# A gather of expert rows: row numbers that VectorE moved between quarters go through TensorE and ScalarE, and gelu's polynomial is written in two operations

## The chip, the cores and the metric

The kernel runs on one core of one Trainium2 chip. The metric is the device time of one execution in microseconds (us), the median of several runs. The engines are called TensorE (PE in the rows), VectorE (DVE), ScalarE (ACT), GpSimd (POOL) and SyncE (SP). The 16 DMA engines move data between HBM and SBUF.

## What is computed

The reference is two blocks of a network on 256 tokens of width 1024, all in float32. The first has two layers. Each layer mixes tokens (latent attention, a Fourier mix, a pooled mix and three gates) and then sends each token through PEER, a layer that picks single experts by product keys:

```python
def _peer(h, w_pq, peer_keys, peer_down, peer_up):
    q = (h @ w_pq).reshape(B, L, PEER_HEADS, 2, PEER_QDIM // 2)
    s = jnp.einsum("blhpd,hpkd->blhpk", q, peer_keys, ...)
    sv, si = lax.top_k(s, PEER_TOPK)
    cand = (sv[..., 0, :, None] + sv[..., 1, None, :]).reshape(...)
    cidx = (si[..., 0, :, None] * N_KEYS + si[..., 1, None, :]).reshape(...)
    top_s, pos = lax.top_k(cand, PEER_TOPK)
    eidx = jnp.take_along_axis(cidx, pos, axis=-1)
    gate = jax.nn.softmax(top_s, axis=-1)
    ...
        a = jnp.einsum("tkd,td->tk", peer_down[ee], hh, ...)
        act = (gg * jax.nn.gelu(a)).astype(hh.dtype)
        return jnp.einsum("tk,tkd->td", act, peer_up[ee])
```

With 8 heads and 16 experts a head, each token reads 128 rows of `peer_down` and 128 rows of `peer_up`, 4 KB each, out of 16,384 rows a layer. The second block (feed-forward layers, a convolution, an attention) is not touched by the change.

## The kernel before

**Gathers.** PEER runs three times: for the tokens of layer 0 ("x0"), the context of layer 0 ("c0") and the tokens of layer 1 ("x1"). Each has two token blocks t of 128 tokens, so there are six gathers G (0 to 5). Tokens lie on the 128 partitions. A gather has 16 groups of 8 experts a token. For a group, GpSimd issues eight indirect DMAs of 512 KB (128 rows of 4 KB) from `peer_down` and eight from `peer_up`, in the order down 0, down 1, up 0, down 2, up 1, down 3 and so on. All go to the same eight buffers `rows[:, j]`: up rows of group g enter buffer j when VectorE has used down row j of group g+1 (`down_done`), and down rows of group g+2 enter it when TensorE has used up row j of group g (`upp_done`). Gathers 1, 2, 3 and 5 are joined to the one ahead of them without a break.

**A group on the engines.** VectorE multiplies each down row with the token's h and sums it (L2017), eight times, into `a8`. Then come the three operations of gelu's polynomial (L2023, L2025, L2027), ScalarE's tanh (L1553), and on VectorE two operations and a masked copy `act_masked` (L2043). The up rows are summed by TensorE in quarters of 32 partitions: the row for token 32*j+m and slot i lies in quarter i, not in the token's own, and so both the activations and the row numbers have to be brought to other quarters. For the activations TensorE does it (`move`, L1011: four products of a masked tile with `quad_id`, one for each quarter of the output), and ScalarE copies the result (L1544) and makes eight small weight tiles (L1549). For each up row TensorE then runs two products (L1024).

**Row numbers.** `route` on VectorE finds the experts of one head (k < 8) in two parts; k >= 8 turns a set of heads into row numbers and gates. With t = 0 the sets are heads (0,1), (1,2), (2,4), (4,8), stages 8 to 11; with t = 1 (0,4), (4,8), stages 8 and 9. That makes 18 sets. Part 1 of such a stage computes the numbers `ia` as floats, writes them as integers to `idx` (L1996) for the down gathers, and calls `moved_rows` (L1959), which writes them to `idx_moved` in the quarters that the up gathers need, by 16 small operations of 32 partitions each (4 source quarters by 4 target quarters; 4, 8 or 16 columns). Gates follow (L1999 to L2001), then the mark "route", for which GpSimd waits ahead of the fetches that need the set.

**Order.** Every engine runs the same list of stages, written out by hand. During a gather, each group has two places, a and b, for stages of other work. TensorE's group n is: move(n-1), the stages of a, the up products of n-1, the stages of b. VectorE's is: the eight down rows and the polynomial, the stages of a, the activations, the stages of b. ScalarE's is: the weight tiles of n-1, the stages of a, tanh(n), the stages of b. Engines take their queues strictly in that order. A stage is a list of waits and instructions on each engine that has a part in it; `route` has parts on VectorE and (the exponent) on ScalarE, none on TensorE. `scoring` runs the first query chunks `pq` 0 to 2 and then the routes 0 and 8 of t = 0 ahead of a gather; `begin` puts chunks 3 to 8 and the remaining routes of t = 0 into its first groups. SyncE streams weight chunks of 1 MB into three ring slots, each when TensorE has used the one before in that slot.

Of the kernel before, what the change touches and what calls it, by code (L numbers as in the profile page):

```python
# [13 lines left out]
P = 128  # L14
# [13 lines left out]
KEYS = 128  # L28
TOP = 16
NEG = -3.0e38  # L30
GROUP = 8
GROUPS = P // GROUP
# [39 lines left out]
def routes(r, t, ks):  # L72

    return [("route", r, t, k, part) for k in ks for part in range(2)]
# [3 lines left out]
RANKS = [(0, 8, 1, 9, 2, 3, 10, 4, 5, 6, 7, 11), (0, 1, 2, 3, 8, 4, 5, 6, 7, 9)]  # L78

# [9 lines left out]

def begin(r, slots):  # L90
# [4 lines left out]
    for n, take in ((2, 1), (3, 1), (4, 2), (5, 2), (6, 2), (7, 1), (8, 1), (9, 1), (10, 1), (11, 1), (12, 2), (13, 1)):  # L95
        slots[n] += ranks[0:take]
        ranks = ranks[take:]
    assert not ranks
# [20 lines left out]
def beside_x0():  # L119
# [8 lines left out]
    for n, st in enumerate(routes("x0", 1, RANKS[1])):  # L128
        slots[14 + n // 2].append(st)
# [10 lines left out]
    while at < 64:  # L140
        take = 2 if at % 2 == 0 else 1
        slots[at] += ranks[0:take]
        ranks = ranks[take:]
# [4 lines left out]
def beside_c0(late):  # L148
# [7 lines left out]
    place(0, late)  # L156
    at = len(late)
    for n, st in enumerate(routes("c0", 1, RANKS[1])):
        slots[at + n - (n + 1) // 5].append(st)
# [10 lines left out]
def beside_x1():  # L170
# [3 lines left out]
    for n, st in enumerate(routes("x1", 1, RANKS[1][0:5])):  # L174
        slots[14 + n + n // 2].append(st)
    for n, st in enumerate(routes("x1", 1, RANKS[1][5:])):
        slots[32 + n + n // 2].append(st)
# [93 lines left out]
def plan2():  # L271
# [31 lines left out]
    "route": (6, ["x0", "c0", "x1"]),  # L303
    "fin": (2, ["x0", "c0", "x1"]),
# [12 lines left out]
def chunks_of(st):  # L317
# [4 lines left out]
    if name in ("start", "final", "pre", "hT2", "fb", "upper", "lower"):  # L322
        return []
# [50 lines left out]
def build(nc, A, out):  # L374
# [19 lines left out]
    with ctx:  # L394
# [253 lines left out]
        def _(pe):  # L648
# [347 lines left out]

            def take(run):
# [317 lines left out]
            def ao():  # L1315
                for hh in range(H2):
# [5 lines left out]
                       "gate": gate, "gpre": gpre, "ybc": ybc, "out": out_, "pq": pq, "take": take, "gather": gather, "fb": fb, "fin": fin}  # L1322
# [12 lines left out]
        def _(act):  # L1335
# [366 lines left out]
            def moba():  # L1702
# [11 lines left out]
                for hh in range(H2):  # L1714
# [7 lines left out]
                    if hh:  # L1722
# [5 lines left out]
                       "gate": gate, "gpre": gpre, "out": out_, "pq": pq, "take": take, "route": route, "gather": gather, "fb": fb, "fin": fin, "final": final, "upper": upper}  # L1728
# [10 lines left out]
        def _(dve):  # L1739
# [213 lines left out]
            def moved_rows(t, of, l, cols):  # L1953

# [725 lines left out]
```

## Time and profile before

| | us |
|---|---|
| median of 3 runs | 3950.91 |
| runs | 3947.59 to 3951.95 |
| profiled execution: whole time | 3944.24 |
| profiled execution: span of the core | 3942.1 |
| busy: TensorE / VectorE / ScalarE / GpSimd | 2894.0 / 2407.6 / 881.6 / 1512.2 |

The profile is that of one execution. Its span goes from the first to the last instruction; the whole time lies 2.1 us above it. The gathers run from about 402 us to 1976 us (x0 and c0) and from 2152 us to 2858 us (x1). "DMA share" is the mean busy share of the 16 DMA engines; it comes out slightly over 1 where they are full. The rows beside a timeline's instruction in square brackets are the idle time ahead of it and what ended it.

### The profile page before, as it was taken

To read this page: it belongs to the slowest core of one execution; us is meant where nothing else is said; L and a number is where in the kernel's file an instruction comes from. 1 tells how busy PE (TensorE), PEld (TensorE's weight loads), DVE (VectorE), ACT (ScalarE), POOL (GpSimd) and SP (SyncE) were. 2 spreads that over 40 slices of the span, in tenths; PEclk is the share of its full clock that TensorE was granted. 3 is DMA by queue.
4 is the path that set the end of the run, shared out by engine and by line. 5 is a ranking of instruction groups with operands and counts; after the bars stand their busy time and mean duration, and the time that the engine had idled before them with its cause. 6 is when DMAs were issued, how large, how long until landed. Compare 5 with 4: busy or idle time off the path is not lost. (4 is left out here: it accounts for less than half of the span.)

```text
span 3942.1 us, 45161 instructions
## 1 busy us (share of the span) xinstructions
PE 2894.0 (73%) x14886; PEld 1757.0 (45%) x14886; DVE 2407.6 (61%) x5465; ACT 881.6 (22%) x2042; POOL 1512.2 (38%) x1757
## 2 busy tenths in 40 slices
PE   5999875666785675766678544444489979999899
PEld 2475631233251131222246200000088869798798
DVE  2312789645469888554433987776465866565565
ACT  1301111121111111211131110111133633334433
POOL 0000566646456666766601577777700000000000
PEclk8999987889887787888899776677799989999999
DMA  6476999989899999999904999999955325454444
GB/s 269 185 259 226 350 401 361 360 336 372 329 406 400 377 401 377 408 403 410 407 32 180 371 384 400 393 399 407 380 170 177 125 82 198 166 195 173 150 161 159
DMA packets 274185, 1156.95 MB, mean 293 GB/s; under 512 B 31057, under 2 KB 31825, under 8 KB 235602
## 3 DMA queue, kind: packets, MB, share of 16 engines
q0 software_dynamic: 221184, 805.40, 52.2%
q1 hardware_dynamic: 52818, 349.25, 24.4%
q8 instruction: 97, 1.59, 0.2%
q14 instruction: 86, 0.70, 0.0%
HBM read 1153.49 MB, written 1.05 MB: 293 GB/s over the span
## 5 line engine op out<-in xcount | busy, mean ns | idle before, releaser
L1024 PE MATMUL ps<-rows,diag 128*32 128x512 f32 x3072 | 881.4, 767 | 804.3 <-DMA rows<-in_peer_up,iup 799.7
L2017 DVE CUSTOM_DVE_ANT_0 rows<-rows,ps 128x1024 f32<-128x1024 f32 x768 | 921.1, 1219 | 501.6 <-DMA rows<-in_peer_down,idown 466.5
L2504 POOL DMA_INDIRECT rows<-in_peer_up,iup x768 | 727.0, 947 | 402.9 <-DVE a L2017 242.4
L2504 POOL DMA_INDIRECT rows<-in_peer_down,idown x768 | 731.6, 953 | 363.8 <-PE ps L1024 198.4
L1024 PEld LDWEIGHTS ps<-rows,diag 128*32 128x32 f32 x3072 | 123.6, 121 | 1497.6 <-DMA rows<-in_peer_up,iup 1449.7
L1086 PE MATMUL ps<-hT_hi,w_hi 128*128 128x256 f32 x1600 | 453.0, 283 | 8.9 <-DVE hT_lo L2160 8.9
L1088 PE MATMUL ps<-hT_lo,w_hi 128*128 128x256 f32 x1600 | 453.8, 284 | 0.0
L1087 PE MATMUL ps<-hT_hi,w_lo 128*128 128x256 f32 x1600 | 452.2, 283 | 0.0
L2576 POOL TENSOR_TENSOR ss<-nwt,minus_half 128x1 f32<-128x1 f32 x24 | 13.2, 549 | 1072.6 <-DVE nwt L1767 1072.6
L2150 DVE TENSOR_TENSOR w_lo<-wring,w_hi 128x2048 fp32r<-128x2048 f32 x120 | 274.7, 2291 | 112.1 <-ACT w_hi L1610 111.4
L1086 PEld LDWEIGHTS ps<-hT_hi,w_hi 128*128 128x128 f32 x1600 | 306.1, 191 | 11.0 <-issue 10.9
L1087 PEld LDWEIGHTS ps<-hT_hi,w_lo 128*128 128x128 f32 x1600 | 305.5, 191 | 0.1
L1088 PEld LDWEIGHTS ps<-hT_lo,w_hi 128*128 128x128 f32 x1600 | 304.5, 190 | 0.0
L1610 ACT ACTIVATE w_hi<-wring 128x2048 fp32r<-128x2048 f32 x120 | 229.2, 1911 | 114.4 <-DMA wring<-in_wdn 84.3
L2511 POOL COPY idown<-idx 128x8 uint32<-128x8 uint32 (+1 forms) x96 | 19.0, 198 | 585.4 <-DVE gates L2001 585.0
L924 PE MATMUL ps<-hT,wring 128*128 128x256 f32 x928 | 213.8, 390 | 27.2 <-ACT shared L1461 24.5
L924 PEld LDWEIGHTS ps<-hT,wring 128*128 128x128 f32 x928 | 178.4, 195 | 61.3 <-issue 23.9
L1544 ACT ACTIVATE act_moved<-ps 128x8 f32<-128x8 f32 x96 | 17.1, 178 | 703.7 <-PE ps L1011 703.7
L1549 ACT ACTIVATE diag<-quad,act_moved 128x32 f32<-128x32 f32 x768 | 173.1, 307 | 3.1
L978 PE MATMUL ps<-hT,wring 128*128 128x256 f32 x768 | 171.2, 382 | 1.9 <-ACT hT L1345 1.9
L1553 ACT ACTIVATE th<-g 128x8 f32<-128x8 f32 x96 | 19.9, 207 | 618.2 <-DVE g L2027 618.2
L978 PEld LDWEIGHTS ps<-hT,wring 128*128 128x128 f32 x768 | 144.8, 191 | 26.2 <-issue 6.3
(314 smaller groups left out, 3948.9 us busy)
## 6 DMA issues: line engine op xcount, KB each, us to landing
wring<-in_wgu SPq DMA_DIRECT2D x66, 1024.0 KB, 4.9
wring<-in_wdn SPq DMA_DIRECT2D x33, 1024.0 KB, 4.9
wring<-in_wG SPq DMA_DIRECT2D x29, 1024.0 KB, 8.1
rows<-in_wmod SPq DMA_DIRECT2D x27, 1024.0 KB, 8.4
wring<-in_wpq SPq DMA_DIRECT2D x24, 1024.0 KB, 6.1
rows<-in_wgu SPq DMA_DIRECT2D x22, 1024.0 KB, 4.8
wring<-in_wmod SPq DMA_DIRECT2D x21, 1024.0 KB, 6.9
rows<-in_peer_down,idown POOLq DMA_INDIRECT x768, 7.4
```

The lines of the kernel that those rows point to most:

```text
L924: last = pe.matmul(b[:, dt * TOK:(dt + 1) * TOK], w[:, k * 256 + dt * P:k * 256 + (dt + 1) * P], hT[:, k, :], start=(k == 0), stop=(k == K ...
L978: last = pe.matmul(b[:, hp * TOK:(hp + 1) * TOK], w[:, k * 256 + hp * P:k * 256 + (hp + 1) * P], hT[:, k, :], start=(k == 0), stop=(k == K ...
L1024: ins = pe.matmul(ps[qd:qd + QUAD, UPB + half, :], quad_w[:, j, :], rows[:, j, half * 512:(half + 1) * 512], start=(first and j < QUADS), ...
L1086: pe.matmul(out_, lh[l_at], rh[r_at], start=start, stop=False, skip_group_check=skip)
L1087: pe.matmul(out_, ll[l_at], rh[r_at], start=False, stop=False, skip_group_check=skip)
L1088: return pe.matmul(out_, lh[l_at], rl[r_at], start=False, stop=stop, skip_group_check=skip)
L1549: act.activation(quad_w[:, j, :], quad_id, ACT.Copy, scale=act_moved[:, j:j + 1]).then_inc(diag_ready, 1)
L1553: act.activation(th8[:, :], g2[:, :], ACT.Tanh, scale=GELU_C).then_inc(gelu_th, 1)
L1610: act.activation(W2_HI[c % SLOTS2], W2[c % SLOTS2], ACT.Copy).then_inc(hi_ready, 1)
L2017: dve.tensor_tensor_reduce(out=rows[:, j, :], in0=rows[:, j, :], in1=h_ps, scale=1.0, scalar=0.0, op0=ALU.mult, op1=ALU.add, accum_out=a8[ ...
L2150: dve.tensor_tensor(W2_LO[c % SLOTS2], w, W2_HI[c % SLOTS2].bitcast(f32), ALU.subtract).then_inc(lo_ready, 1)
L2504: pool.indirect_dma_start(out=rows[:, j, :], out_offset=None, in_=table, in_offset=bass.IndirectOffsetOnAxis(ap=offs[:, j:j + 1], axis=0)) ...
```

## The change

The 16 small operations of a set are replaced. VectorE writes the numbers to `idx` with a copy (in layer 1 after an add for the layer's base), and multiplies them with a mask into the tile `eq`, so that each quarter's share of the columns is apart. A new stage "moved" does the rest: on TensorE four products of `quad_id` with `eq`, into one of the three PSUM banks that turn during a gather; on ScalarE a copy from there to `idx_moved` and a mark "moved". GpSimd waits for that mark ahead of the up rows that need the set. VectorE waits, ahead of the next set's part 0, until TensorE has read `eq`. The polynomial 1 + c*a^2 times a is written as (c*a)*a and then (that + 1)*a, two operations in place of three.

The stage "moved" follows its route in the list. Where the route ends a place, "moved" goes into the next place (a to b, b to the next group's a), ahead of what is there. In `scoring` it follows route 8 directly, with chunks 3 and 4 behind it. In `begin` the set 9 of t = 0 lies in place b of group 0: chunk 5, route 9, chunk 6, moved 9, chunks 7 and 8; place a of group 1 then has, in x0, the transposes of c0 (`hT`) and one gate product (`gpre`) ahead of the up products of group 0. For c0, set 9 of t = 0 stands with its "moved" in one place (x0's group 30 a, counted over both blocks).

```diff
 def routes(r, t, ks):
-    return [("route", r, t, k, part) for k in ks for part in range(2)]
+    return [st for k in ks for st in [("route", r, t, k, 0), ("route", r, t, k, 1)] + [("moved", r, t, k)] * (k >= 8)]
...
+def spread(slots, ranks, counts):
+    for n, take in counts:
+        while take:
+            slots[n].append(ranks[0])
+            take -= ranks[0][0] == "route"
+            ranks = ranks[1:]
+        if ranks and ranks[0][0] == "moved":
+            slots[n + 1].append(ranks[0])
+            ranks = ranks[1:]
...
 def begin(r, slots):
     slots[0] += [("pq", r, 3), ("pq", r, 4)] + routes(r, 0, (1,))
-    slots[1] += [("pq", r, 5)] + routes(r, 0, (9,)) + [("pq", r, c) for c in (6, 7, 8)]
+    slots[1] += [("pq", r, 5)] + routes(r, 0, (9,))[0:2] + [("pq", r, 6)] + routes(r, 0, (9,))[2:] + [("pq", r, c) for c in (7, 8)]
...
+            def moved(run, t, k):
+                h0, h1 = SETS[t][k - 8]
+                n = TOP * (h1 - h0)
+                at_mark(pe, "sent", run, set_mark(t, k - 8))
+                b = job(("ix", (run, t, k)))
+                for i in range(QUADS):
+                    last = pe.matmul(b[QUAD * i:QUAD * (i + 1), 0:n], quad_id, eq[:, n * i:n * (i + 1)],
+                                     start=True, stop=True, tile_position=(0, QUAD * i), skip_group_check=True)
+                ended(last, ("ix", (run, t, k)))
...
+            def moved(run, t, k):
+                h0, h1 = SETS[t][k - 8]
+                key = ("ix", (run, t, k))
+                at_evac_of = at_mm(act, key)[:, 0:TOP * (h1 - h0)]
+                copy(idx_moved[t][:, TOP * h0:TOP * h1], at_evac_of, key)
+                at_evac(act, key)
+                act.sem_inc(mark["moved"], 1)
...
             def route(run, t, k, part_):
...
+                before = SENDS[:SENDS.index((run, t, k))][-1:]
+                if part_ == 0 and before:
+                    dve.wait_ge(mm_done, mm_at["ix", before[0]])
...
-                v(dve.tensor_scalar(idx[t][:, cols], ia[:, cols], float(l * KEYS * KEYS), None, ALU.add))
-                moved_rows(t, ia, l, cols)
+                if l:
+                    v(dve.tensor_scalar(ia[:, cols], ia[:, cols], float(l * KEYS * KEYS), None, ALU.add))
+                dve.tensor_copy(idx[t][:, cols], ia[:, cols])
+                n = TOP * heads_
+                sent = ia[:, cols].rearrange("p (s i) -> p i s", i=QUADS).unsqueeze(3).broadcast_to([P, QUADS, n // QUADS, QUADS])
+                mask = quad_of.unsqueeze(1).unsqueeze(1).broadcast_to([P, QUADS, n // QUADS, QUADS])
+                masked = eq[:, 0:QUADS * n].rearrange("p (i s j) -> p i s j", i=QUADS, j=QUADS)
+                dve.tensor_tensor(masked, sent, mask, ALU.mult).then_inc(mark["sent"], 1)
...
-                    dve.tensor_tensor(g1[:, :], a8[:, :], a8[:, :], ALU.mult).then_inc(gelu_step, 1)
-                    dve.wait_ge(gelu_step, 3 * g + (base + 1))
-                    dve.tensor_scalar(g1[:, :], g1[:, :], GELU_A, 1.0, ALU.mult, ALU.add).then_inc(gelu_step, 1)
-                    dve.wait_ge(gelu_step, 3 * g + (base + 2))
-                    dve.tensor_tensor(g2[:, :], g1[:, :], a8[:, :], ALU.mult).then_inc(gelu_in, 1)
+                    dve.scalar_tensor_tensor(g1[:, :], a8[:, :], GELU_A, a8[:, :], ALU.mult, ALU.mult).then_inc(gelu_step, 1)
+                    dve.wait_ge(gelu_step, 2 * g + (base + 1))
+                    dve.scalar_tensor_tensor(g2[:, :], g1[:, :], 1.0, a8[:, :], ALU.add, ALU.mult).then_inc(gelu_in, 1)
...
                 def offsets(dst, g, of=idx[t], ranked=None, moved=None):
...
+                    if moved is not None:
+                        at_mark(pool, "moved", run, set_mark(t, moved))
...
-                down(1, 1, (iup[0], 0, idx_moved[t]))
+                down(1, 1, (iup[0], 0, idx_moved[t], None, 0))
...
-                    pair(1, ranked=2)
-                    pair(2)
+                    pair(1, ranked=2, moved=1)
+                    pair(2, moved=2)
...
-                with pool.Fori(GROUPS // 4, GROUPS // 2 - 1) as m:
+                pair(GROUPS // 4, moved=len(SETS[t]) - 1)
+                with pool.Fori(GROUPS // 4 + 1, GROUPS // 2 - 1) as m:
                     pair(m)
```

## Rows read from the trace of the kernel before

**Rows 1.** Page: busy time of the engines; transfers by slice (40 of 98.6 us, tenths)

```profile
PE 2894.0 (73%) x14886; PEld 1757.0 (45%) x14886; DVE 2407.6 (61%) x5465; ACT 881.6 (22%) x2042; POOL 1512.2 (38%) x1757
...
DMA  6476999989899999999904999999955325454444
```

**Rows 2.** Windows of all engines (stretch, length, busy by engine, clock, DMA share, GB/s)

```profile
2594.00:2614.50 20.50, 9.37 (x40) 1.59 (x40) 13.88 (x39) 2.19 (x11) 15.53 (x19) 0.67 1.03 409
459.30:486.80 27.50, 22.11 (x101) 11.93 (x96) 25.80 (x80) 5.24 (x22) 17.94 (x20) 0.88 1.03 410
552.70:709.70 157.00, 89.04 (x368) 32.95 (x366) 149.34 (x446) 18.63 (x80) 96.89 (x110) 0.78 0.94 365
1139.20:1165.70 26.50, 25.05 (x135) 18.45 (x134) 20.93 (x64) 4.46 (x15) 15.29 (x18) 0.96 1.01 396
1190.10:1213.50 23.40, 18.36 (x96) 9.51 (x95) 21.93 (x73) 4.30 (x17) 15.92 (x19) 0.93 1.03 411
1348.10:1372.70 24.60, 17.22 (x64) 5.77 (x63) 21.80 (x63) 3.11 (x12) 17.90 (x22) 0.79 1.01 392
1441.50:1469.50 28.00, 23.38 (x102) 12.78 (x101) 26.39 (x71) 3.06 (x13) 18.05 (x20) 0.94 1.03 408
1533.00:1562.20 29.20, 10.64 (x43) 2.30 (x44) 27.38 (x83) 3.98 (x21) 17.83 (x20) 0.75 0.97 379
2207.30:2234.80 27.50, 9.76 (x40) 1.63 (x40) 25.74 (x81) 4.27 (x20) 18.41 (x21) 0.67 1.00 385
2447.30:2471.80 24.50, 9.37 (x40) 1.58 (x40) 23.21 (x54) 4.27 (x20) 17.78 (x20) 0.79 1.03 409
2188.00:2200.00 12.00, 4.78 (x12) 0.59 (x12) 11.68 (x30) 0.21 (x1) 7.52 (x9) 0.57 0.86 308
```

**Rows 3.** Timeline of VectorE (start, duration in us), x0 and then x1

```profile
398.11 0.17 DVE L1996 TENSOR_SCALAR idx<-shared 128x16 uint32<-128x16 f32 x1
398.32 2.81 DVE L1959 TENSOR_SCALAR diag<-shared 32x4 uint32<-32x4 f32 x16
...
433.80 0.17 DVE L1996 TENSOR_SCALAR idx<-shared 128x16 uint32<-128x16 f32 x1
...
446.70 0.17 DVE L2023 TENSOR_TENSOR g<-a 128x8 f32<-128x8 f32 x1
446.90 0.17 DVE L2025 TENSOR_SCALAR g<-g 128x8 f32<-128x8 f32 x1
...
2656.30 3.34 DVE L1959 TENSOR_SCALAR diag<-shared 32x16 uint32<-32x16 f32 x16
```

**Rows 4.** Groups of instructions by shape (busy us, mean ns)

```profile
L2043 DVE TENSOR_TENSOR act_masked<-act,quad 128x32 f32<-128x32 f32 x96 | 18.7, 195 | 3.3
...
L1990 DVE TENSOR_TENSOR shared<-shared,iota 128x256 f32<-128x256 f32 x12 | 5.1, 424 | 0.3
...
L1011 PE MATMUL ps<-act_masked,quad 128*32 128x8 f32 x768 | 36.8, 184 | 3.3 <-DVE act_masked L2043 3.3
...
L1544 ACT ACTIVATE act_moved<-ps 128x8 f32<-128x8 f32 x96 | 17.1, 178 | 703.7 <-PE ps L1011 703.7
```

**Rows 5.** Timeline of TensorE at the start of x0's gather

```profile
394.62 7.07 PE L978 MATMUL ps<-hT,wring 128*128 128x256 f32 x32
...
432.73 2.01 PE L988 MATMUL ps<-keysT,shared 128*128 128x128 f32 x16
...
446.67 1.06 PE L1024 MATMUL ps<-rows,diag 128*32 128x512 f32 x8
```

**Rows 6.** Timeline of GpSimd, same stretch

```profile
439.51 0.94 POOL L2504 DMA_INDIRECT rows<-in_peer_up,iup  x1 [15.49 <-DVE a L2017]
...
449.53 0.93 POOL L2504 DMA_INDIRECT rows<-in_peer_down,idown  x1 [0.30 <-PE ps L1024]
```

**Rows 7.** Timeline of TensorE at the start of x1's gather

```profile
2194.67 1.92 PE L1024 MATMUL ps<-rows,diag 128*32 128x512 f32 x4 [9.47 <-DMA rows<-in_peer_up,iup]
...
2201.42 1.05 PE L1024 MATMUL ps<-rows,diag 128*32 128x512 f32 x4 [0.37 <-DMA rows<-in_peer_up,iup]
```

More of the change, by code:

```diff
@@ L87, in scoring, with one_each @@
     return [[("take", r)], [("pq", r, 0)], [("pq", r, 1)], [("pq", r, 2)], routes(r, 0, (0, 8))]
+def spread(slots, ranks, counts):
[7 more added lines that the diff above has]
+            ranks = ranks[1:]
+    assert not ranks
+def one_each(n0, count, at):
+    where = [at(n0, n) for n in range(count)]
+    return [(n, where.count(n)) for n in sorted(set(where))]
 def begin(r, slots):
     slots[0] += [("pq", r, 3), ("pq", r, 4)] + routes(r, 0, (1,))
-    slots[1] += [("pq", r, 5)] + routes(r, 0, (9,)) + [("pq", r, c) for c in (6, 7, 8)]
+    slots[1] += [("pq", r, 5)] + routes(r, 0, (9,))[0:2] + [("pq", r, 6)] + routes(r, 0, (9,))[2:] + [("pq", r, c) for c in (7, 8)]
     ranks = routes(r, 0, RANKS[0][4:])
[L95 to L98, printed above, removed]
+    spread(slots, ranks, ((2, 1), (3, 1), (4, 2), (5, 2), (6, 2), (7, 1), (8, 1), (9, 1), (10, 1), (11, 1), (12, 2), (13, 1)))
 def during(r, slots):
@@ L127, in beside_x0 @@
     begin("x0", slots)
-    for n, st in enumerate(routes("x0", 1, RANKS[1])):
-        slots[14 + n // 2].append(st)
+    spread(slots, routes("x0", 1, RANKS[1]), one_each(14, 20, lambda a, n: a + n // 2))
     slots[2].append(("hT", "c0", 2))
@@ L141, in beside_x0 @@
         take = 2 if at % 2 == 0 else 1
-        slots[at] += ranks[0:take]
-        ranks = ranks[take:]
+        if ranks[0][0] == "moved":
+            slots[at].append(ranks.pop(0))
+        while take:
+            st = ranks.pop(0)
+            slots[at].append(st)
+            take -= st[0] == "route"
         at += 1
@@ L154, in place @@
             slots[n + i * step].extend(s if isinstance(s, list) else [s])
[L156 to L159, printed above, removed]
+    at = -1
+    for st in late:
+        at += st[0] == "route"
+        slots[at + (st[0] == "moved")].append(st)
+    at += 1
+    spread(slots, routes("c0", 1, RANKS[1]), one_each(at, 20, lambda a, n: a + n - (n + 1) // 5))
     at += 16
@@ L321, in chunks_of @@
         return [("wmod", (st[1], 2 * st[2] + n), SLOT_W) for n in range(2)]
-    if name in ("start", "final", "pre", "hT2", "fb", "upper", "lower"):
+    if name in ("start", "final", "pre", "hT2", "fb", "upper", "lower", "route", "moved"):
         return []
@@ L1321, in _ @@
                        "start": start, "mod": mod, "norm": norm, "hT": hT_, "zA": zA_, "kv": kv, "zF": zF, "four": four, "q": q_, "att": att,
-                       "gate": gate, "gpre": gpre, "ybc": ybc, "out": out_, "pq": pq, "take": take, "gather": gather, "fb": fb, "fin": fin}
+                       "gate": gate, "gpre": gpre, "ybc": ybc, "out": out_, "pq": pq, "take": take, "moved": moved, "gather": gather, "fb": fb, "fin": fin}
             def run_stages(stages):
@@ L1727, in _ @@
                        "start": start, "norm": norm, "hT": hT_, "zA": zA_, "kv": kv, "zF": zF, "four": four, "q": q_, "att": att,
-                       "gate": gate, "gpre": gpre, "out": out_, "pq": pq, "take": take, "route": route, "gather": gather, "fb": fb, "fin": fin, "final": final, "upper": upper}
+                       "gate": gate, "gpre": gpre, "out": out_, "pq": pq, "take": take, "route": route, "moved": moved, "gather": gather, "fb": fb, "fin": fin, "final": final, "upper": upper}
             def run_stages(stages):
```

27 lines of the change are left out of this document (11 added, 16 removed).

## The prediction

> **What bounds the kernel now.** I read the page first, then windows, then timelines. The page's slices show that the transfer engines are at nine tenths or more in most slices of the gathers, while VectorE is busy for 61% of the whole and TensorE for 73% [rows 1]. Shares over the whole do not settle it, so I cut the gathers at the first product of each group. A group is eight down rows and eight up rows; both use the same eight row buffers, so its length is set by the slowest of three things: the transfers, VectorE, and the chain row, product, sum, next row.
>
> In a group without routing, VectorE works 13.88 of 20.5 us, the transfers are at 1.03 and 409 GB/s, which is as high as that column goes: transfers set the pace, and VectorE has some 6.6 us to spare (the first line of [rows 2]). Where a part of the routing lies in the group, the picture turns: 25.80 of 27.5 us, 21.93 of 23.4, 26.39 of 28.0, 23.21 of 24.5 (of the sixteen sets below, the rows have eleven, three of them inside the stretch that follows; the others repeat these); and six groups of x0 in a row take 157 us with VectorE busy for 149.34 and the transfers down to 0.94 [rows 2]. There every microsecond taken from VectorE can shorten the group, unless the transfers are full anyway.
>
> The diff works on 18 sets of row numbers, six in each of the gather pairs x0, c0 and x1 (four with token block 0, called 8 to 11 after their stages, two with block 1). Sixteen lie within groups; set 8 of x0 and of x1 lies ahead of the first row, with all of the gather behind it.
>
> **What VectorE loses.** For a set of one head, the removed work is the conversion into `idx` (0.17 us, 0.21 to the next start) and the sixteen small ones of `moved_rows`, 2.81 us together [rows 3]. For four heads `moved_rows` takes 3.34 us [rows 3]; with its conversion I count 3.5. The small ones cost nearly the same whether they carry 4 or 16 columns, so their number is the price.
>
> **What VectorE gains.** A copy into `idx`, 0.17 us by the conversion that it replaces [rows 3], and one masked product. The product has 64 elements a partition for one head and 256 for four; the nearest rows are 195 ns for 32 elements of the same masking and 424 ns for 256 elements of a product with repeated operands [rows 4]. I take 0.22 and 0.42 us; the ends are 0.2 and 0.45. In x1 (layer 1) an add comes on top, 0.21 us by the same conversion. So a set saves 3.02 - 0.39 = 2.6 us with one head, 3.5 - 0.6 = 2.9 with four, and 0.2 less in x1. A further wait stands ahead of the next set's first part: VectorE waits until TensorE has read `eq`. That product was issued at least a group earlier, so I cost it at nothing; if it came late, the whole of VectorE's queue, the row products first, would stand.
>
> **Gelu.** Each operation of the chain starts 0.20 us after the one ahead of it [rows 3], so one fewer saves 0.2 us in each of 96 groups, 19 us in all. In a group with 6.6 us to spare it is hidden by the transfers. I count it in the groups bound by VectorE, six in the long stretch of x0 and about ten others.
>
> **What TensorE and ScalarE get.** Four products and one ScalarE copy for each set. The move of the activations has the same four products at 184 ns an entry, side by side in four quarters; its ScalarE copy takes 178 ns [rows 4]. Mine have 16 to 64 columns where those have 8. I take 0.3 and 0.2 us, 18 times; 9 us on two engines that mostly wait. The cost is not the work but the place: both engines take their queues in order, and the products wait for VectorE's masked result. In most sets the stage stands one half-group behind the routing part that feeds it, where TensorE would wait for rows anyway. Three places are different.
>
> At the scoring of x0, TensorE ran its query products without a gap from 394.62 to 432.73 us [rows 5]. Now set 8's products stand ahead of the fourth query chunk, and VectorE has them ready at 398.11 + 0.17 + 0.22 = 398.5. TensorE stands for 4 us, and behind it wait all later chunks, the activation move, the transposes of c0 and its first gate product. Set 9's products then stand between chunks 6 and 7: VectorE is ready at about 431.5 (its conversion came at 433.80 [rows 3]; the start moves by 2.6, gelu by 0.2, and 0.4 for the copy and product come on top). So chunk 7 starts at about 432 instead of 425, and the first up products, which began at 446.67 with hardly a wait [rows 5], begin near 452.7. Their rows come earlier now (the fetches began at 439.51, held by VectorE [rows 6]; both sets save 2.6, so 434.3), but the next down rows need the buffers back. GpSimd issued the first of them at 449.53 [rows 6]; it now waits for TensorE, which with rows at hand did two in 1.06 us (the eight entries of [rows 5]; four make a row), so until 452.7 + 0.5 = 453.2. These come nearly 4 us late at the first; the fetches then follow each other in 0.94 + 0.30 = 1.24 us [rows 6], the pace that up and down rows had before, so the last is not earlier than before either. ScalarE's tanh of group 1 is queued behind the gate product too and VectorE waits for it, but ends before those rows land. So what sets 8 and 9 save in x0, 5.2 us, is used up here, and I count nothing for them.
>
> In x1 there are no transposes or gate product behind the chunks. The first up products began at 2194.67 after TensorE had waited 9.47 us [rows 7]; the same shift of 7 us stays inside that wait and still leaves them 1 to 2 us earlier than before, against rows that come 5 us earlier. GpSimd wants the first buffer back only after its eight up fetches at 1.24 us, 10 us later, so this is covered and sets 8 and 9 of x1 count in full. The third place is set 9 of c0, where the up products of one group start about 3 us late; I count half of its saving.
>
> The gather's waits: GpSimd waits for ScalarE's mark ahead of the up rows of a set. By the order of stages the mark comes at least ten us before that fetch (set 8 of x0: about 399.5, against nine down fetches of 1.24 us from a start near 400), so nothing.
>
> **The sum.** In full where VectorE is idle for under 2 us and the transfers are under about 1.00; half where the transfers stand at 1.01 to 1.03, since then less of it can be used; nothing where VectorE waits for 5 us (set 8 of c0, 20.93 of 26.5 [rows 2]).
> - x0: sets 8, 9 nothing; set 10 half, 1.4; the long stretch 3 x 2.85 + 6 x 0.2 = 9.75. Together 11.1.
> - c0: set 9 1.3, set 11 (21.80 of 24.6) 1.0, block 1: 1.4 (1.03) and 2.8 (0.97), all [rows 2]; set 10, in a group hardly longer than a plain one, 0.5 as my guess between 0 and 1.3; gelu 0.5. Together 7.5.
> - x1: sets 8 and 9 2.4 each, set 10 2.5 (1.00 [rows 2]), set 11 1.3, block 1: 1.3 and 2.6 as in c0, whose windows these repeat; gelu 0.8. Together 13.3.
>
> That is 32 us of the 68 that VectorE sheds (49 with the sets, 19 with gelu). From the profiled execution, 3942.1 us of span and 3944.2 in all, it leaves 3912; that execution lay 6.7 us under the median of the runs, 3950.9, so from the median 3919 us. What comes behind the gathers (TensorE's second block) only moves forward.
>
> **A rule against the change.** After the 9.47 us wait above, TensorE's first four products took 1.92 us where four took 1.05 a few us later [rows 7], and the granted clock of that stretch is 0.57 [rows 2], so most of it lay at the 1.2 GHz level. The new 4 us wait ahead of the fourth chunk could do the same: none of that chunk or all of it, 7.07 us more. Set 9's wait hides the first 1 us or so. The Trainium skill says so too (TensorE: Matmul & The Clock Gate, "Why this matters for your kernels": idle gaps between bursts of products take the clock back to its lower level); the trace agrees, with the 0.57 named. By that rule the sum would lose about 5 us in x0 and 2 to 3 in x1, and come out near 3926.
>
> **Rivals.**
> - Transfers hide it. For: 1.03 in half the windows. Against: 0.94 over the long stretch. Then that stretch, less what TensorE's wait costs in x0, is all that stays: 8 us, 3943. 20%.
> - The clock falls at both starts, as above: 3926. 15%.
> - More of it counts: x0's start is not paced by TensorE, and gelu counts in other groups: 32 + 5 + 5 + 8 = 50, or up to all 68: 3901 to 3883. Against: 6.6 us to spare in plain groups. 9%.
> - Slower: ScalarE's tanh stands behind its new copy, which waits for TensorE and so for VectorE; VectorE then waits for tanh before it can make the activations. At 5 us in each of 18 sets that is 90 - 32 = 58 us, 4009; it decides from 2.2 us a set. Against: only three stages stand in the same half-group as their routing. 7%.
>
> **Numbers.** The forecast itself 49%, 3908 to 3928. About 0.2%, 8 us, is what a measurement can tell. Of the hidden case somewhat more than half falls inside it. Faster 0.81, same 0.12, slower 0.07. Range 3898 to 3944: it takes in the clock case, nearly all of the hidden one and the near end of the larger.
>
> **What would show it.** Right: VectorE busy for about 60 us less (68 less the gaps between instructions); the six groups of x0 in about 147 us; the first rows of x0 fetched 2.6 us earlier, but the third down group near 453 after the first products; a hole of 4 us in TensorE ahead of the fourth chunk. Wrong, if the routing groups keep their length with the transfers at 1.03, if products after the hole take twice as long, or if VectorE's waits for tanh (the activations' first operation) grow.

## The result, and the profile after

The changed kernel takes 3930.83 us (median of 5, 3929.54 to 3932.51) against 3950.91 for the kernel before (also a median of 5, 3947.59 to 3952.65): a ratio of 0.9947, 95% interval 0.9936 to 0.9958. That is 20 us where 32 were forecast; the direction and the range hold, and the likeliest case's own range (3908 to 3928) is missed by 3 us. The profiled execution is a median one (3930.8 us whole, 3929.0 of span), while that of before lay 6.7 us under its median, so a comparison of the two profiles shows 13 of the 20 us.

The page after, busy times (to set against [rows 1]):

```profile
PE 2903.7 (74%) x15030; PEld 1768.9 (45%) x15030; DVE 2343.2 (60%) x5105; ACT 886.7 (23%) x2060; POOL 1512.8 (39%) x1757
```

VectorE sheds 64.4 us (about 60 were forecast), TensorE takes on 9.7, of which 4.3 are two slow chunks (below), and ScalarE 5.1 (9 were forecast for both). The new operations, groups by shape (busy us, mean ns | idle ahead of them):

```profile
L2040 DVE TENSOR_TENSOR shared<-shared,quad 128x256 f32<-128x256 f32 x9 | 3.8, 417 | 0.0
...
L2040 DVE TENSOR_TENSOR shared<-shared,quad 128x64 f32<-128x64 f32 x6 | 1.3, 217 | 0.0
...
L1027 PE MATMUL ps<-shared,quad 128*32 128x16 f32 x48 | 1.7, 209 | 19.3 <-DVE shared L2040 19.3
...
L1379 ACT ACTIVATE diag<-ps 128x16 uint32<-128x16 f32 x6 | 1.1, 182 | 16.8 <-PE ps L1027 16.8
```

The masked products cost 217 and 417 ns, as taken from [rows 4] (0.22 and 0.42 us). The timeline of VectorE at a set and at a polynomial, to set against [rows 3]:

```profile
395.03 0.17 DVE L2035 CAST idx<-shared 128x16 uint32<-128x16 f32 x1
395.11 0.22 DVE L2040 TENSOR_TENSOR shared<-shared,quad 128x64 f32<-128x64 f32 x1
...
416.67 0.17 DVE L2066 SCALAR_TENSOR_TENSOR g<-a 128x8 f32<-128x8 f32 x1
416.87 0.17 DVE L2068 SCALAR_TENSOR_TENSOR g<-g,a 128x8 f32<-128x8 f32 x1
```

The 2.81 us of small operations are gone, and one operation of the polynomial. So the work is priced rightly, and what differs is where it counts. Windows after, cut at the first row product of a group as in [rows 2]:

```profile
428.70:457.30 28.60, 26.07 (x174) 20.65 (x174) 15.98 (x48) 9.77 (x31) 11.53 (x14) 1.00 0.81 291
457.30:485.90 28.60, 14.00 (x69) 5.37 (x69) 22.52 (x65) 3.43 (x14) 20.10 (x23) 0.82 1.00 395
554.40:702.40 148.00, 88.93 (x392) 33.64 (x390) 140.89 (x396) 19.04 (x83) 97.56 (x110) 0.81 0.98 385
1183.70:1209.20 25.50, 14.46 (x94) 8.18 (x93) 18.73 (x57) 4.22 (x16) 15.61 (x20) 0.73 0.99 381
...
1528.20:1554.60 26.40, 10.83 (x51) 2.46 (x52) 24.62 (x67) 4.22 (x20) 18.53 (x20) 0.75 1.02 398
2177.00:2203.00 26.00, 18.09 (x92) 9.76 (x92) 15.88 (x48) 3.78 (x14) 13.60 (x16) 0.81 0.90 340
2203.00:2227.50 24.50, 10.08 (x54) 1.85 (x50) 23.02 (x66) 4.60 (x21) 17.56 (x20) 0.78 1.01 399
2437.00:2458.50 21.50, 9.74 (x48) 1.80 (x48) 20.48 (x39) 3.28 (x17) 16.36 (x19) 0.68 1.03 409
```

Where [rows 2] has the same groups: the six groups of x0 take 148.0 us (157.0), and four groups with routing 26.4 (29.2), 24.5 (27.5), 21.5 (24.5) and, the other way, 25.5 (23.4) and 28.6 (27.5, group 2 of x0). The first and the sixth line are group 1 of x0 and of x1: 28.6 and 26.0 us. The same two windows of the kernel before:

```profile
437.40:459.30 21.90, 15.69 (x77) 7.98 (x77) 16.12 (x49) 2.74 (x7) 13.55 (x16) 0.92 0.81 299
2188.40:2207.30 18.90, 10.09 (x40) 1.57 (x40) 16.04 (x48) 0.34 (x2) 13.13 (x16) 0.73 0.91 337
```

VectorE works the same 16 us in both, yet group 1 is 6.7 and 7.1 us longer. That is the loss to be explained. The timeline of TensorE after, at x0's start:

```profile
395.38 0.31 PE L1027 MATMUL ps<-shared,quad 128*32 128x16 f32 x8 [3.68 <-DVE shared L2040]
395.62 9.88 PE L1002 MATMUL ps<-hT,wring 128*128 128x256 f32 x32
...
406.23 7.07 PE L1002 MATMUL ps<-hT,wring 128*128 128x256 f32 x32
...
429.72 0.26 PE L1027 MATMUL ps<-shared,quad 128*32 128x16 f32 x8
...
450.82 3.64 PE L1058 MATMUL ps<-rows,diag 128*32 128x512 f32 x32
```

and of GpSimd behind it:

```profile
439.57 0.94 POOL L2545 DMA_INDIRECT rows<-in_peer_up,iup  x1 [0.30 <-issue]
452.72 0.93 POOL L2545 DMA_INDIRECT rows<-in_peer_down,idown  x1 [12.21 <-PE ps L1058]
```

TensorE stands 3.68 us ahead of set 8's products, and the chunk behind them takes 9.88 us instead of 7.07. Then all eight up rows are done without a gap from 450.82 (from 446.67 and with gaps in [rows 5]), so they had been there; GpSimd meanwhile stood 12.21 us until 452.72 (0.30 until 449.53 in [rows 6]), and the transfers with it. The page of the stretch from 440 to 453 us, in 40 slices:

```profile
DMA  8999999999989999999999551000000000009905
```

The transfers, the resource that limits most groups, are empty for some 4 us.

### The profile page after: what moved, and what is told of

It reads as the page before. It is cut to its first block and busy times, and to the rows that moved or that the text cites. A ratio compares the mean times of both kernels' runs of the same rounds, so it can differ in the third digit from the quotient of the medians.

```text
span 3929.0 us, 44908 instructions
## 1 busy us (share of the span) xinstructions
PE 2903.7 (74%) x15030; PEld 1768.9 (45%) x15030; DVE 2343.2 (60%) x5105; ACT 886.7 (23%) x2060; POOL 1512.8 (39%) x1757
## 5 line engine op out<-in xcount | busy, mean ns | idle before, releaser
L2554 POOL COPY idown<-idx 128x8 uint32<-128x8 uint32 (+1 forms) x96 | 19.1, 199 | 578.2 <-DVE gates L2044 577.8
L948 PE MATMUL ps<-hT,wring 128*128 128x256 f32 x928 | 216.7, 394 | 24.9 <-ACT shared L1495 22.0
L1002 PE MATMUL ps<-hT,wring 128*128 128x256 f32 x768 | 176.2, 389 | 1.9 <-ACT hT L1379 1.9
L1379 ACT ACTIVATE shared<-ps 128x512 f32<-128x512 f32 (+3 forms) x147 | 80.9, 570 | 293.3 <-PE ps L1002 176.3
```

Of the source, the lines that this page charges most:

```text
L948: last = pe.matmul(b[:, dt * TOK:(dt + 1) * TOK], w[:, k * 256 + dt * P:k * 256 + (dt + 1) * P], hT[:, k, :], start=(k == 0), stop=(k == K ...
L1002: last = pe.matmul(b[:, hp * TOK:(hp + 1) * TOK], w[:, k * 256 + hp * P:k * 256 + (hp + 1) * P], hT[:, k, :], start=(k == 0), stop=(k == K ...
L1379: release(act.activation(dst, src, ACT.Copy) if scale is None else act.activation(dst, src, ACT.Copy, scale=scale), key)
```

## The experiments

The first gather starts between 401.6 and 410.3 us in the profiles of these kernels, though they are nearly alike up to there (401.9 in the changed kernel, 407.2 in its repeat below). So the stretches are counted from first row product to first row product, and shifts ahead of the first are left out. Each entry of the table is the length of a stretch less its length in the kernel before (last line: in e8_half_before), in us; groups 6 to 12 of x0 for instance are 148.0 and 157.0 in the windows, before rounding -9.1. The repeat shows the scatter: 1 us at the starts, 2 in c0.

```
                x0 0-2  2-6   6-12   x0 block 1,   c0      x1 0-2  x1 from 2
                                     12 to the end
before length    50.7   93.4  157.0    95.5      709.8    48.3    618.6
e1_gelu          -0.4   +0.4   -1.3    +0.6       -0.7    -0.3     -3.1
changed          +4.7   +3.8   -9.1    +4.3       -4.9    +6.6     -9.6
e4_c0 (repeat)   +3.7   +3.9   -8.8    +5.1       -2.8    +5.6     -9.5
e2_sets          +5.0   +2.9   -7.8    +1.0       -3.9    +5.0     -8.2
e3_starts        -1.0   +2.6   -9.2    +1.6       -2.9    +1.8    -10.4
e5_both          -0.3   +1.7   -9.0    +0.1       -3.3    +1.7    -10.4
e6_ctx           -4.6   +2.1   -9.1    +1.3       -4.5    +1.5    -10.8
e7_hold          +9.1   +2.9   +0.5    +4.6       +0.2   +10.4     +0.2
e10_weights      -0.7   +1.0   -9.2    +1.9       -5.0    +9.7     -9.5
e11_fill         +4.2   +3.8   -9.5    +0.5       -5.0    +3.5    -10.6
e12_later        -5.1   +3.3   -9.4    +4.5       -3.8    +1.7    -10.1
e9 less e8       +3.4   +2.2  -12.2    -2.3      -11.1    +0.3    -10.4
```

The theory: the stage "moved" makes TensorE wait for VectorE in the middle of its queue, and at the starts of x0 and x1 what is queued behind it is late for the gather. The rivals: the transfers take the saving, or the clock, or the saving isn't there.

The two stretches left out, between x0's groups 12 and c0's scoring and between c0 and x1, change by +0.7 and -3.7 in the changed kernel; with them its line adds up to -7.2, and with the first row, 6.7 us earlier, to the -14 that the two profiles show at the end of the gathers. Of these 6.7 us the prediction gives set 8 2.6; the same program's first row came 5.3 us later in the repeat, so the rest may be scatter, and the profiles place about 10 of the 20 us. The other 6 us of the 20 are how far the profiled execution of before lay under its median; no stretch can be named for them.

**The two halves of the change.** e1_gelu, the kernel before with

```diff
-dve.tensor_tensor(g1, a8, a8, ALU.mult)
-dve.tensor_scalar(g1, g1, GELU_A, 1.0, ALU.mult, ALU.add)
-dve.tensor_tensor(g2, g1, a8, ALU.mult)
+dve.scalar_tensor_tensor(g1, a8, GELU_A, a8, ALU.mult, ALU.mult)
+dve.scalar_tensor_tensor(g2, g1, 1.0, a8, ALU.add, ALU.mult)
```

> The kernel before with the two-operation polynomial alone. Theory (a saving on VectorE counts only in the groups that VectorE ends): 0.2 us in each of about 16 groups, 3 us faster than before, some 3948 us. Rival (VectorE's chain is on the path in every group): 96 x 0.2 = 19 us, 3932.

Measured: 0.9995 (0.9986 to 1.0004), 2 us. And e2_sets, the reverse, the changed kernel with the three operations:

> The changed kernel with the old three-operation polynomial: the 18 sets alone. Theory: the sets bring nearly the whole change, 17 of its 20 us, some 3934 us. Rival (the polynomial brought it, and the sets lose at the starts what they gain elsewhere): 3948 or more.

Measured: 3934.84 us, 0.9958 (0.9944 to 0.9971). The sets bring nearly all of it. The 19 us that the polynomial takes off VectorE are hidden by the plain groups, as the prediction has it.

**The order at the starts.** e3_starts:

```diff
-    return [..., [("pq", r, 2)], routes(r, 0, (0, 8))]
+    return [..., [("pq", r, 2)], routes(r, 0, (0, 8))[0:4]]
-    slots[0] += [("pq", r, 3), ("pq", r, 4)] + routes(r, 0, (1,))
+    slots[0] += [("pq", r, 3), ("moved", r, 0, 8), ("pq", r, 4)] + routes(r, 0, (1,))
-    slots[1] += [("pq", r, 5)] + r9[0:2] + [("pq", r, 6)] + r9[2:] + [("pq", r, c) for c in (7, 8)]
+    slots[1] += [("pq", r, 5)] + r9[0:2] + [("pq", r, c) for c in (6, 7, 8)] + r9[2:]
```

(r9 stands for routes(r, 0, (9,)).)

> The changed kernel with two stages of each start moved back in the list, for x0 and x1 alike: the products of set 8 behind chunk 3 instead of ahead of it, those of set 9 behind chunk 8 instead of between 6 and 7. No work is added or taken away. Theory (TensorE, held ahead of chunk 3 by VectorE, starts the up products of group 0 late, and that lengthened group 1 by 6.7 us in x0 and 7.1 us in x1): no hole ahead of chunk 3, its products at 7.1 us instead of 9.9 and 8.5, the up products of group 0 about 6 us earlier, and 10 to 13 us off the changed kernel, 3918 to 3921. First rival (as in the prediction: the hold matters in x0 alone, where transposes and a gate product follow the chunks): 5 us off, 3926, and x1's groups as they were. Second rival (the transfers limit both starts): within 3 us of the changed kernel, group 1 as long as it was.

Measured: 3920.14 us, 0.9921 (0.9907 to 0.9934); the changed kernel's program beside it on the same chip (e4_c0, below) 3936.29. Its timeline of TensorE, x0:

```profile
402.70 0.25 PE L1027 MATMUL ps<-shared,quad 128*32 128x16 f32 x8
402.89 7.17 PE L1002 MATMUL ps<-hT,wring 128*128 128x256 f32 x32
```

No wait, and the chunk takes 7.17 us. Its windows of group 1, x0 and x1:

```profile
432.50:455.10 22.60, 19.91 (x141) 14.87 (x140) 15.93 (x47) 8.68 (x29) 12.36 (x15) 1.00 0.94 340
2175.20:2194.60 19.40, 9.72 (x46) 1.63 (x40) 15.85 (x48) 2.88 (x13) 13.61 (x16) 0.74 1.02 400
```

28.6 became 22.6 and 26.0 became 19.4, with VectorE's work the same (15.9 us); part of TensorE's lies ahead of the group now. The first rival, x1 covered, and the second, transfers, both fall.

**The hold alone.** e7_hold, the kernel before with

```diff
+                if run != "c0" and c in (3, 7):
+                    at_mark(pe, "sent", run, {3: 1, 7: 2}[c])
```

> The kernel before with the wait alone: in x0 and x1 TensorE waits ahead of chunk 3 until VectorE has written the row numbers of set 8, and ahead of chunk 7 for those of set 9; VectorE keeps its sixteen small operations, nothing is moved to TensorE. So it has the hold and none of the savings. Prediction's view: x0 some 4 us longer (third down group fetched near 454 instead of 449.5), x1 nothing, since 9.5 us of waiting for rows cover it: 3955. Rival (x1 loses as much, because the weights that TensorE's chunks release go out later and into the up rows): 4 us in x0 and 3 to 7 in x1, 3958 to 3963. If the hold isn't the cause at all: 3951, no group changed.

Measured: 3973.89 us, 1.0040 (1.0027 to 1.0053), more than either view. The wait comes twice, and the chunk behind each is slow:

```profile
400.85 9.96 PE L982 MATMUL ps<-hT,wring 128*128 128x256 f32 x32 [3.60 <-DVEq L2001]
...
438.85 9.74 PE L982 MATMUL ps<-hT,wring 128*128 128x256 f32 x32 [3.74 <-DVEq L2001]
```

In the changed kernel the second wait is absent in x0 (429.72 above has none), because VectorE, with set 8's small operations gone, is sooner done with set 9. Its masked product of set 8 started at 395.11, that of set 9 33 us later:

```profile
427.98 0.22 DVE L2040 TENSOR_TENSOR shared<-shared,quad 128x64 f32<-128x64 f32 x1
```

In e7_hold TensorE was let go at 400.85 and 438.85, 38 us apart. So e7_hold holds TensorE for longer than the change does. The starts grow by 9.1 and 10.4 us, c0's scoring by 4.6 and groups 2 to 6 of x0 by 2.9; the rest stays within 0.5. In x1 the waits are 3.61 and 5.95 us and the chunks behind them take 8.84 and 9.77: TensorE is 14 us late, more than the 9.47 us that the prediction counted as cover. So this run shows that a hold costs time at both starts, but not whether the change's 7 us are covered in x1; that is settled by e3_starts and the next runs.

**What is late in x1.** In the changed kernel TensorE begins the up products of x1's group 0 at 2186.91 (2194.67 in [rows 7]) and has three rows at hand, but the next land late:

```profile
2186.91 1.91 PE L1058 MATMUL ps<-rows,diag 128*32 128x512 f32 x12 [1.02 <-ACT diag L1591]
2192.21 1.06 PE L1058 MATMUL ps<-rows,diag 128*32 128x512 f32 x4 [3.38 <-DMA rows<-in_peer_up,iup]
2196.00 1.92 PE L1058 MATMUL ps<-rows,diag 128*32 128x512 f32 x4 [2.74 <-DMA rows<-in_peer_up,iup]
```

GpSimd has the first buffer in time, as predicted, but then waits for TensorE behind those rows:

```profile
2189.07 0.94 POOL L2545 DMA_INDIRECT rows<-in_peer_down,idown  x1 [0.31 <-PE ps L1058]
...
2198.74 0.94 POOL L2545 DMA_INDIRECT rows<-in_peer_down,idown  x1 [3.72 <-PE ps L1058]
```

The transfers' issues from 2179 to 2203 us (KB each, median us to landing):

```profile
wring<-in_wgu SPq DMA_DIRECT2D x2, 1024.0 KB, 10.5
...
rows<-in_peer_up,iup POOLq DMA_INDIRECT x8, 11.9
```

The same in e5_both, 2173 to 2198 us: 7.1 us a row.

```profile
rows<-in_peer_up,iup POOLq DMA_INDIRECT x8, 7.1
```

SyncE loads the second block's first weights when chunks 6 to 8 give up their ring slots. If TensorE is late, these loads meet the up rows: counted from the gather's first row product, SyncE begins to issue them after 16.4 us in the kernel before (at 2175.41), 26.5 in the changed one (2174.51) and 20.9 in e3_starts (2165.39). e10_weights sets only them back (in e5_both):

```diff
+            sp.wait_ge(down_done, P * 4 + 2 * GROUP)
             chunks2_to(SLOTS)
```

> e5_both with one wait more, on SyncE: the first three weight chunks of the second block (1 MB each) and the loads behind them are held until VectorE has done the down rows of group 1 of x1, about 10 us later than their slots come free. TensorE's order stays that of e5_both. Theory for x1's start (the hold of TensorE cost time there only because it set those loads back into the fetch of the first up rows): up rows of group 0 land some 12 us after their issue instead of 6, and group 1 of x1 goes from about 19.4 back to 24 us or more; 3 to 6 us over e5_both. Rival (the late products themselves cost it): group 1 within 1 us of e5_both's.

Measured: 3929.89 us, 0.9939 (0.9926 to 0.9952), against e5_both's 3926.13, 0.9929 (0.9917 to 0.9941). The medians can't tell, but the group can:

```profile
2165.70:2193.20 27.50, 12.51 (x48) 1.79 (x41) 15.90 (x48) 3.38 (x16) 14.63 (x18) 0.69 0.86 325
```

27.5 us against 19.4 in e5_both, with TensorE's order unchanged. Its issues from 2160 to 2194 us:

```profile
rows<-in_peer_up,iup POOLq DMA_INDIRECT x8, 8.6
rows<-in_peer_down,idown POOLq DMA_INDIRECT x8, 13.6
```

The up rows take 8.6 us to land, less than the expected 12; more of it falls on the down rows behind them. So late weights are enough to cause a loss of x1's size.

**The clock.** e11_fill:

```diff
+                if t == 0 and k == 8 and run != "c0":
+                    for i in range(7):
+                        pe.matmul(b[:, 0:TOK], hT[:, i, 0:P], hT[:, i, :], start=True, stop=True)
                 at_mark(pe, "sent", run, set_mark(t, k - 8))
```

> The changed kernel with seven idle products (128x256, of data that lies ready) on TensorE in the hole ahead of the products of set 8 in x0 and x1; they take some 3.1 of its 3.7 us, and nothing uses their result. The hold by VectorE stays. Theory (the hole also cost clock: chunk 3 took 9.9 and 8.5 us at a granted 0.72 and 0.83 where others take 7.1): chunk 3 at 7.1 us and 1.00 in both, TensorE's later work 2.8 and 1.5 us earlier, group 1 of x0 up to 2.8 us shorter, 2 to 4 us off the changed kernel in all. Rival (chunk 3 is slow because the transfers or the numbers' products disturb it): it stays at 9 us.

Measured: 3928.26 us, 0.9948 (0.9932 to 0.9965). Its timeline of TensorE:

```profile
394.63 3.19 PE L1027 MATMUL ps<-hT 128*128 128x256 f32 x14
398.47 0.26 PE L1030 MATMUL ps<-shared,quad 128*32 128x16 f32 x8 [0.66 <-DVE shared L2043]
398.65 7.17 PE L1002 MATMUL ps<-hT,wring 128*128 128x256 f32 x32
...
432.27 0.25 PE L1030 MATMUL ps<-shared,quad 128*32 128x16 f32 x8 [2.15 <-DVE shared L2043]
```

The chunk is at full speed (granted clock 1.00 from 398.7 to 405.9 us), so the slow chunk was the clock's. But in x0 TensorE now waits 2.15 us at set 9, and the start gains 0.5 us, no more than the scatter. The start of x1 gains 3.1 of the 4.8 us that e3_starts gains there (+1.8 for +6.6). So in x0 the place of the wait costs more than the clock; in x1 the clock seems the larger part, with a scatter of 1 us. The ratio of the whole is the changed kernel's (0.9947).

**c0's scoring.** e4_c0:

```diff
         if ranks[0][0] == "moved":
-            slots[at].append(ranks.pop(0))
+            slots[at + (ranks[0][3] == 9)].append(ranks.pop(0))
```

> The changed kernel with one stage moved back by half a group: set 9 of c0 has its products behind the up products of that group instead of ahead of them. Theory (TensorE's order again: with 28 products waiting behind the set's masked numbers, GpSimd gets the buffers late): the two groups around it, 25.5 and 23.2 us long, shorten by about 4 us together; some 3927 us. Rival (their down rows landed late for another reason, the transfers): no change within 2 us, 3929 to 3933.

Set 9's stage comes out of the loop behind this branch, so the order stayed as it was and this is the changed kernel over again: 3936.29 us, 0.9958 (0.9943 to 0.9973). It tells nothing of c0 and is used as a repeat. e5_both is e3_starts with an edit that does move the stage:

```diff
             st = ranks.pop(0)
-            slots[at].append(st)
+            slots[at + (st[0] == "moved")].append(st)
```

> The list with set 8 behind chunk 3, set 9 behind chunk 8 (as in e3_starts), and now also set 9 of c0 in the next half-group, behind the up products that it stood ahead of (what e4_c0 was meant to do). Theory (TensorE's order also cost c0's scoring): ahead of those up products TensorE no longer waits 10 us for VectorE; the two groups around it shorten by about 4 us together, and the whole is 4 us under e3_starts, 3916 against 3920. Rival (those rows or the buffers are late for another reason): the two groups stay within 1 us and the time at 3920.

Measured: 0.9929 (0.9917 to 0.9941), no gain on e3_starts. In the table this stretch is +0.1 in e5_both, but also +0.5 and +1.0 in kernels where set 9 stands as in the changed one, and +4.6 in e7_hold, which has no such stage. What costs 0 to 5 us there stays open.

**Further places.** e6_ctx takes up what [rows 5] showed, the up products behind c0's transposes and a gate product:

```diff
-    slots[2].append(("hT", "c0", 2))
+    slots[3].append(("hT", "c0", 2))
-    place(2, early[0:9], 2)
+    place(3, early[0:1])
+    place(4, early[1:9], 2)
```

> e5_both with the transposes of c0 and the first gate product moved from place a to place b of group 1 of x0, behind the up products of group 0. Theory (in x0's start the up products wait for TensorE's queue and not for rows): they begin about 10 us earlier, as soon as rows land, near 438 us, the third down group is fetched from about 443 instead of 449, and group 1 loses 3 to 5 us; the time is 3 to 5 us under e5_both. Rival (the transfers limit that group now): no change within 2 us.

Measured: 3913.88 us, 0.9903 (0.9888 to 0.9917), the fastest here. TensorE now waits for the rows and not they for it:

```profile
437.82 6.89 PE L1059 MATMUL ps<-rows,diag 128*32 128x512 f32 x20 [5.01 <-DMA rows<-in_peer_up,iup]
```

The third down group is fetched from 442.31, ten us before the changed kernel's, and group 1 takes 18.7 us instead of 28.6. Of the 12 us between the medians of e5_both and e6_ctx the table's stretches show 4.6, about what was expected; the first row came 4.9 us earlier in the profile, which is within its scatter. e12_later then puts every remaining "moved" at the end of a place b (odd slots), for all three lists:

```diff
+def later(slots):
+    for n in range(1, len(slots)):
+        held = [st for st in slots[n] if st[0] == "moved"]
+        if held and (n % 2 == 0 or slots[n][-1] not in held):
+            slots[n] = [st for st in slots[n] if st not in held]
+            slots[n | 1] = slots[n | 1] + held
+    return slots
```

> e6_ctx with the products of every remaining set at the end of a place b, behind the up products and the other work of that place, in all three gathers; TensorE waits for VectorE's masked numbers only where nothing is queued behind them but the next move. Theory (the place costs at more than the starts: with set 10 of x0, TensorE waited 3.25 us ahead of a gate product and the up products behind it came late, and in all TensorE sat 81 us ahead of these products): the stretch of x0 from group 2 to group 6, 2.1 us longer in e6_ctx than in the kernel before, gets some 3 us shorter; TensorE's waiting there falls below 30 us; 3 to 5 us under e6_ctx's 0.990 of the kernel before, about 0.9895 to 0.989. Rival (the other places are covered): within 2 us of e6_ctx, the stretch unchanged.

Measured: 3919.68 us, 0.9919 (0.9905 to 0.9933): a miss. TensorE's waits ahead of the sets' products (us in all, times, the longest), in the changed kernel and in e6_ctx:

```profile
PE ps L1027 <- DVE shared L2040: 39.4, 11, 10.6
...
PE ps L1028 <- DVE shared L2041: 16.1, 6, 7.4
```

(The 81 us of the expectation count most waits twice, ahead of the products and ahead of the loads of their weights, which the profile lists as an engine of its own.) The idle time there in e12_later:

```profile
  DVE shared L2051: 0.2, 1
```

No stretch got shorter by it, and TensorE's waits for up rows grew from 758.5 to 781.2 us. Outside of the starts those waits cost nothing that shows: TensorE would have waited for rows.

**What the transfers hide.** e8_half_before and e9_half_new fetch half of each up row:

```diff
-pool.indirect_dma_start(out=rows[:, j, :], out_offset=None, in_=table,
+pool.indirect_dma_start(out=rows[:, j, 0:cols], out_offset=None, in_=table.rearrange("n (two d) -> (n two) d", d=cols),
```

> The kernel before, but of each up row only 2 KB of the 4 are fetched (512 of its 1024 numbers; the rest of the buffer keeps what lay there, so the sums of the up rows aren't the reference's). All instructions stay; the rows of a group fall from 8 MB to 6. With its partner e9_half_new it shows what the transfers hide of VectorE's saving. Theory (GpSimd issues a row each 1.24 us, 20 us a group, so plain groups stay at 20 us, and in the groups with routing the transfers have room): the groups that were at 1.0 of the transfers shorten; some 30 to 60 us faster than before.

> e5_both with the same half up rows. Theory (the transfers hide most of what VectorE sheds outside of the long stretch of x0, and take back what a shortened group gained in the next one): against e8_half_before it is 40 us or more faster, where e5_both is 28 under the kernel before at whole rows. Rival (GpSimd's issuing or other waits hide it, not the transfers): the same 25 to 30 us.

Measured: 0.9745 (0.9724 to 0.9766) and 0.9654 (0.9638 to 0.9670), 3851.17 and 3813.32 us, so 38 us between them where whole rows give 28. The theory's side, a little short of its 40; but the two ratios are known to 8 and 6 us to either side, so 38 against 28 isn't clear of noise by itself. By the table the 10 us come from the long stretch of x0 (-12.2 for -9.1) and from c0 (-11.1 for about -4); x1 is unchanged.

## Why the prediction was right, and where it was not

The time fell inside the range, but a term of 4.8 us came out as a loss, and the width of the range covered that.

**Right.** VectorE's bookkeeping (64.4 us), the rule that a microsecond counts where VectorE is idle for under 2 us (long stretch 9.1 for 9.75; x1 from group 2 on 9.6 for 13.3 less 4.8, that is 8.5; c0's gathers 4.9 for 7.5 less 1.3, 6.2), and gelu: 1.2, 0.5 and 0.8 us counted in x0, c0 and x1; alone it gave 2 (0.05%, with an interval that holds zero). At x0's start the hole was 3.68 us for 4. That the first up products and the third down group came near the times worked out (450.82 for 452.7, 452.72 for 453.2) is in part luck: TensorE reached the hole at 391.70, 2.9 us earlier than in the profile before (394.62), and the slow chunk, which the forecast's sum does not have, took 2.8 us of that back.

**The step that failed** is "so this is covered and sets 8 and 9 of x1 count in full". It asked only whether TensorE would give the first buffer back in time, and it did (2189.07, after 0.31 us). It left out what TensorE's chunks release: 3 MB of weights and 0.5 MB more that go through the same transfers as the rows. From its first row on x1's start should have won set 9's 2.4 us; it lost 6.6, 9 us on the wrong side. e3_starts and e10_weights show it: TensorE's order is 4.8 of the 9 us, the clock's part included. The other 4.2 stay in e3_starts, where the stretch carries 19.1 MB (50.1 us at 382 GB/s) for 17.9 before (48.3 at 371), 3 us more at 410 GB/s: rows that start earlier meet the same loads. The rest of the 4.2 is open. The Trainium skill says (DMA: Bandwidth & Descriptors, "Issuing engines are not separate DMA queues") that transfers issued by different engines run on the same 16 DMA engines and interleave; the 11.9 us of a row beside SyncE's loads, against 7.1 in e5_both, agree.

**Mis-sized** is "So what sets 8 and 9 save in x0, 5.2 us, is used up here". Set 8's 2.6 us lie ahead of the first row, so 2.6 of loss behind it were expected; it was 4.7. Part of it is the clock, which the prediction left to a rival: the chunk behind the wait ran at a granted 0.72 in x0 and took 2.8 us more, and at 0.83 in x1, 1.5 us more:

```profile
395.60:405.40 9.80, 9.80 (x41) 8.20 (x34) 2.64 (x6) 0.18 (x1) 6.77 (x9) 0.72 0.60 181
...
2142.50:2150.90 8.40, 8.40 (x40) 7.18 (x33) 1.81 (x5) 0.18 (x1) 5.93 (x8) 0.83 0.60 191
```

So the rule of the Trainium skill that was weighed against the change (TensorE: Matmul & The Clock Gate, "Why this matters for your kernels") did apply. The chunks took 1.4 and 1.2 times as long, not twice. By e11_fill, lifting it gives back only 0.5 us in x0, where set 9's wait takes its place, and 3.1 in x1. That rival's 3926 lies nearer to the measured 3931 than the forecast's 3919, but of its 5 us in x0 only 0.5 came back with the clock.

**Set 10 of x0** was counted half, 1.4 us; its four groups grew by 3.8. In the changed kernel TensorE stood 3.25 us ahead of it, but e6_ctx and e12_later have no such wait and the stretch is still 2.1 and 3.3 longer, and e7_hold, with no set on TensorE at all, has +2.9. The stretch in the kernel before and in e6_ctx:

```profile
459.30:552.70 93.40, 68.92 (x296) 30.77 (x291) 77.73 (x240) 12.51 (x50) 62.39 (x73) 0.84 1.02 406
...
448.90:544.40 95.50, 77.25 (x351) 39.66 (x350) 75.22 (x221) 15.07 (x57) 63.32 (x74) 0.86 1.03 410
```

With the transfers at 1.02 before, "half" should have been nothing. What grows is what they carry: length times GB/s gives 37.9 MB before, 39.2 in e6_ctx and 38.6 in the changed kernel (97.1 us at 398 GB/s). At 410 GB/s that is 3.0 and 1.8 us more, enough for e6_ctx's 2.1 and for half of the changed kernel's 3.8. The rest, and the +2.2 with half rows, was not settled. **c0's scoring**, 1.3 us of gain counted and 4.3 lost, scatters in the repeats and isn't the change's for certain.

**The rivals.** "Transfers hide it" holds for gelu and for some 10 us elsewhere, not for the starts as a whole. "More counts" would have needed x0's start to be free of TensorE; e6_ctx does that by another order and gets 40 us, not 50. Of the slower case its sign did show: VectorE's waits for tanh grew from 39.5 to 53.1 us. But 10.3 of the 13.6 us are one wait at x0's start, behind c0's gate product and not behind a copy, and VectorE waits for rows after it, as the prediction had it:

```profile
451.97 0.17 DVE L2074 SCALAR_TENSOR_TENSOR g<-th,a 128x8 f32<-128x8 f32 x1 [10.34 <-ACT th L1595]
...
457.25 1.22 DVE L2060 CUSTOM_DVE_ANT_0 rows<-rows,ps 128x1024 f32<-128x1024 f32 x1 [1.70 <-DMA rows<-in_peer_down,idown]
```

## What to carry to other kernels

When work moves from a busy engine to idle ones, price its place in their queues and not the work: here the small products cost nothing, two waits of under 4 us cost some 5 us each with the clock that they took along (the starts of the changed kernel against e3_starts), and eight others, 31 us in all, cost nothing that the runs without them show. Ask of everything behind the wait not only who uses its result but what it releases, buffers and ring slots above all, and which transfers that sets back into which others. Put a stage that waits for another engine behind the long work whose end frees something, and check with a kernel that differs in the order alone.

## What the runs showed that was not expected

TensorE's clock fell after waits as short as 3.6 us: the 7.07 us chunk took 9.96, 9.74, 9.88, 8.84 and 8.54 us behind waits of 3.60, 3.74, 3.68, 3.61 and 3.88, 9.77 behind one of 5.95, and 7.17 behind waits of 1.15 and 2.15 or when products of no use filled most of the hole. With half of each up row left out, two plain groups of e8_half_before still took 19.7 and 20.5 us, with the transfers' share at 0.90 and 0.92: GpSimd issues a row each 1.24 us there too, 19.8 us for sixteen, so plain groups have a second limit close behind the transfers.
